# Dilated attention in a two-block transformer kernel: heads one at a time, or two at a time with the outputs turned

### What is the reference?

```python
def dilated_attention(h, w_in, w_out, rel_bias):
    proj = (h @ w_in).reshape(B, S, N_GROUPS, 3, H_A, DH_A)
    for g, (window, dilation) in enumerate(DILATED_GROUPS):   # (128,1) (512,4) (2048,16)
        ...
        # scores q.k * dh**-0.5 + bias by distance, masked to the window
        o, lse = dilated_group(proj[:, :, g, 0], proj[:, :, g, 1], proj[:, :, g, 2],
                               bias_g, dilation, radius)
        ...
    wts = jax.nn.softmax(jnp.stack(lses, axis=0), axis=0)
    o = jnp.einsum('gbsh,gbshd->bshd', wts, jnp.stack(outs, axis=0))
    return o.reshape(B, S, D_A) @ w_out
```

### What was edited?

Two heads (one in the upper 64 partitions, one in the lower) go through each step together, so there are 16 steps in place of 32. TensorE computes the scores alone, and alternates between the two heads. VectorE adds the bias in the same pass that takes the maximum, and writes the sum to SBUF. For that the queries are stored in reversed order within each half, so that the bias fits as it was loaded; the transposes of the probabilities go by the flipped identity and put the order right. VectorE normalises the probabilities before the transpose. ScalarE copies the transposed probabilities. In the value products the values are now the stationary operand, so that the output comes out turned, two heads into the two halves of the partitions; ScalarE copies it straight to `mT_2`, and the output projection waits for it block by block. The transposes of `yD` go.

```diff
-        mT_2 = row[:, :, :].rearrange("p a b -> p (a b)")[:, 0:KD * SEQ].rearrange("p (k t) -> p k t", k=KD)
         gu_low = work_all[:, 2048:2560].rearrange("p (a c) -> p a c", a=2)
         flatY = yR[:, :, :, :].rearrange("p a b c -> p (a b c)")
+        mT_2 = flatY[:, 0:KD * SEQ].rearrange("p (k t) -> p k t", k=KD)
         qR = flatY[:, 0:TT * 768].rearrange("p (t n) -> p t n", t=TT)
         kR = flatY[:, TT * 768:2 * TT * 768].rearrange("p (t n) -> p t n", t=TT)
...
         vec_2_sb = qkT[:, 0:2, :].rearrange("p a b -> p (a b)")
-        hankel_2 = flatM[:, 0:2560].rearrange("p (n c) -> p n c", n=4)
+        bias_2 = flatM[:, 0:2560].rearrange("p (n c) -> p n c", n=4)
         flip_2 = flatM[:, 2560:2688]
+        biased_2 = xn_flat[:, 0:1024].rearrange("p (b c) -> p b c", b=2)
         qkD = qkT[:, 0:12, :].rearrange("p (b n) t -> p b n t", b=2)
         vD = flatR[:, 0:1536].rearrange("p (b t n) -> p b t n", b=2, t=TT)
-        yD = flatY[:, 0:2048].rearrange("p (t n) -> p t n", t=TT)
         probs = work_all[:, 0:1024].rearrange("p (b c) -> p b c", b=2)
         probsT = work_all[:, 1024:2048].rearrange("p (b c) -> p b c", b=2)
...
@@ -457,15 +458,20 @@
 
             n, bank = (g - PIECES_DIL) % 8, ps[:, 6 + g % 2, :]
             b = ((g - PIECES_DIL) // 8) % 2
+            if n < 6 and n % 2:
+                return qkD[:, b, n, :], bank[:, 0:SEQ], 1.0
             if n < 6:
-                return qkD[:, b, n, :], bank[:, 0:SEQ], (HD ** -0.5 if n % 2 == 0 else 1.0)
+
+                q = qkD[:, b, n, :]
+                return (bass.AP(tensor=q.tensor, offset=q.offset + P - 1, ap=[q.ap[0], [P, 2], [-1, P]]),
+                        bank[:, 0:SEQ], HD ** -0.5)
             return vD[:, b, n - 6, :], bank[:, 0:A_COLS], n - 6
 
-        def dilated_turn_copy(g):
-
-            kp, bank = g - (PIECES_DIL + 64), ps[:, 6 + g % 2, :]
-            return (mT_2[:, 2 * kp:2 * kp + 2, :].rearrange("p k (j r) -> p k r j", r=4),
-                    bank.rearrange("p (k r j) -> p k r j", k=2, r=4), None)
+        def dilated_out(hp):
+
+
+            return (mT_2[:, hp, :].rearrange("p (j r) -> p r j", r=4),
+                    ps[:, 4 + hp % 2, 0:SEQ].rearrange("p (r j) -> p r j", r=4))
 
         def retention_copy(g):
...
@@ -1226,77 +1232,68 @@
                     if n in (2, 5, 7):
                         pending[0] += 1
 
-            def dilated_scores(d):
-                head, qt = d // 2, d % 2
-                hp, r = head // 2, slice(64 * (head % 2), 64 * (head % 2) + 64)
+            def dilated_scores(s):
+
+
+                hp, qt = s // 2, s % 2
                 b = hp % 2
-                if d % 4 == 0:
+                if qt == 0:
+                    pe.wait_ge(*piece_copied(PIECES_DIL + 8 * hp + 5))
+                if s:
+                    pe.wait_ge(biased_2_ready, 2 * s)
+                for g in range(N_GROUPS):
+                    for j in range(2):
+                        r = slice(64 * j, 64 * j + 64)
+                        q = qkD[r, b, 2 * g, qt * P:(qt + 1) * P]
+                        k = qkD[r, b, 2 * g + 1, :] if g == 0 else qkD[r, b, 2 * g + 1, qt * P:(qt + 1) * P]
+                        o = ps[:, j, 0:256] if g == 0 else ps[:, j, 128 * (g + 1):128 * (g + 2)]
+                        m = mm(o, q, k, True, True)
+                        if g == N_GROUPS - 1:
+                            m.then_inc(scores_2, 1)
+
+            def dilated_turn(s):
+
+
+                if s == 0:
+                    pe.wait_ge(flip_2_in, 16)
+                for j in range(2):
+                    pe.wait_ge(normed_2, 2 * s + j + 1)
+                    if s:
+                        pe.wait_ge(pT_2_ready, 2 * s)
+                    for n in range(4):
+                        last = pe.transpose(ps[:, 2 + j, n * P:(n + 1) * P], probs[:, j, n * P:(n + 1) * P], flip_2)
+                    last.then_inc(turned_2, 1)
+
+            def dilated_values(s):
+                hp, qt = s // 2, s % 2
+                b = hp % 2
+                if qt == 0:
                     for g in (PIECES_DIL + 8 * hp + 6, PIECES_DIL + 8 * hp + 7):
-                        s, v = piece_copied(g)
-                        pe.wait_ge(s, v)
-                if qt == 0:
-                    pe.wait_ge(hankel_2_in[head % 4], 64 * (head // 4 + 1))
-                if d == 0:
-                    pe.wait_ge(flip_2_in, 16)
-                if d >= 2:
-                    pe.wait_ge(exp_2_done, d - 1)
-                S = ps[:, d % 2, :]
-                x = hankel_2[:, head % 4, :]
-                first = 2 * (1 - qt) * 64
-                mm(S[:, 0:256], flip_2, x[:, first:first + 256], True, False, skip_group_check=True)
-                pe.matmul(S[:, 256:512], flip_2, x[:, 384:640], start=False, stop=False, skip_group_check=True)
-                for g in range(N_GROUPS):
-                    q = qkD[r, b, 2 * g, qt * P:(qt + 1) * P]
-                    k = qkD[r, b, 2 * g + 1, :] if g == 0 else qkD[r, b, 2 * g + 1, qt * P:(qt + 1) * P]
-                    o = S[:, 0:256] if g == 0 else S[:, 128 * (g + 1):128 * (g + 2)]
-                    last = pe.matmul(o, q, k, start=False, stop=True, skip_group_check=True)
-                last.then_inc(scores_2, 1)
-
-            def dilated_turn(d):
-                pe.wait_ge(exp_2_done, d + 1)
-                if d >= 2:
-                    pe.wait_ge(pT_2_ready, d - 1)
-                for n in range(4):
-                    last = pe.transpose(ps[:, 2 + d % 2, n * P:(n + 1) * P], probs[:, d % 2, n * P:(n + 1) * P], ident)
-                last.then_inc(turned_2, 1)
-
-            def dilated_values(d):
-                head, qt = d // 2, d % 2
-                b, o = (head // 2) % 2, 64 * (head % 2)
-                pe.wait_ge(pT_2_ready, d + 1)
-                if d >= 2:
-                    pe.wait_ge(stored_2, d - 1)
+                        pe.wait_ge(*piece_copied(g))
+                    if hp >= 2:
+                        pe.wait_ge(stored_2, hp - 1)
+                pe.wait_ge(pT_2_ready, 2 * s + 2)
                 for n, (g, kt) in enumerate(((0, 0), (0, 1), (1, qt), (2, qt))):
-                    last = pe.matmul(ps[:, 4 + d % 2, 0:64], probsT[:, d % 2, n * P:(n + 1) * P],
-                                     vD[:, b, kt, g * P + o:g * P + o + 64], start=n == 0, stop=n == 3)
+                    for j in range(2):
+                        last = pe.matmul(ps[64 * j:64 * j + 64, 4 + hp % 2, qt * P:(qt + 1) * P],
+                                         vD[:, b, kt, g * P + 64 * j:g * P + 64 * j + 64], probsT[:, j, n * P:(n + 1) * P],
+                                         start=n == 0, stop=n == 3, skip_group_check=True)
                 last.then_inc(out_2, 1)
 
             def dilated(c0, p):
                 dilated_pieces(c0, 0, range(8), p)
-                for s in range(NU2 + 2):
-                    hp = s // 4 + 1
+                for s in range(NS2 + 1):
+                    if s:
+                        dilated_turn(s - 1)
+                    if s < NS2:
+                        dilated_scores(s)
+                    hp = s // 2 + 1
                     if hp < 8:
-                        dilated_pieces(c0, hp, (2 * (s % 4), 2 * (s % 4) + 1), p)
-                    if s < NU2:
-                        dilated_scores(s)
-                    if 1 <= s <= NU2:
-                        dilated_turn(s - 1)
-                    if s >= 2:
-                        dilated_values(s - 2)
-                pe.wait_ge(stored_2, NU2)
-                for kp in range(4):
-                    g = PIECES_DIL + 64 + kp
-                    bank = piece_bank_2(g)
-                    for j in range(2):
-                        for tt in range(TT):
-                            k = 2 * kp + j
-                            last = pe.transpose(bank[:, j * SEQ + tt * P:j * SEQ + tt * P + P],
-                                                yD[:, tt, k * P:(k + 1) * P], ident)
-                    last.then_inc(piece_ready, 1)
-                for g in (PIECES_DIL + 66, PIECES_DIL + 67):
-                    s, v = piece_copied(g)
-                    pe.wait_ge(s, v)
-                out_project(c0 + 24, lambda k, tt: mT_2[:, k, tt * P:(tt + 1) * P], KD)
+                        dilated_pieces(c0, hp, range(4 * (s % 2), 4 * (s % 2) + 4), p)
...
@@ -1501,19 +1498,31 @@
                         act.wait_ge(perm_ready, 1)
                     copy_2(PIECES_DIL + n, dilated_copy)
                     done_dilated(n, take_high)
-                for d in range(NU2):
-                    if d // 4 + 1 < 8:
-                        for n in (2 * (d % 4), 2 * (d % 4) + 1):
-                            copy_2(PIECES_DIL + 8 * (d // 4 + 1) + n, dilated_copy)
-                            done_dilated(8 * (d // 4 + 1) + n, take_high)
-                    act.wait_ge(max_2_ready, d + 1)
-                    if d >= 2:
-                        act.wait_ge(turned_2, d - 1)
```

(167 more changed lines are left out.)

### Where does the old version spend its time?

The page is one execution under the profiler, slowest core; times in us unless marked ns, Lnnn a source line. Parts: engine busy times, 40 slices in busy tenths (PEclk is TensorE's granted clock), DMA queues, the critical chain, the costliest instruction groups (busy, mean ns, idle before and its releaser), DMA issues.

```text
span 3049.6 us, 41390 instructions
## 1 busy us (share of the span) xinstructions
PE 2886.1 (95%) x16646; PEld 2465.3 (81%) x16646; DVE 1803.4 (59%) x2719; ACT 1326.3 (43%) x1901; POOL 88.5 (3%) x135
## 2 busy tenths in 40 slices
PE   7999899999999979999999989999999998997998
PEld 6888788688788878878878889996887878883687
DVE  5665466466666536646666654443666665552566
ACT  4453344254544434425454443322545453441444
POOL 1000000000000000000010001110000000000000
PEclk9999899999999989999999999999999999998999
DMA  6544233445455423345555544333454544431453
GB/s 238 191 173 163 105 138 132 161 163 190 167 188 186 166 108 142 125 165 217 186 177 189 190 150 141 130 130 115 172 186 166 186 186 149 162 145 62 156 191 121
DMA packets 49043, 488.42 MB, mean 160 GB/s; under 512 B 6480, under 2 KB 6576, under 8 KB 10520
## 3 DMA queue, kind: packets, MB, share of 16 engines
q1 hardware_dynamic: 43192, 470.44, 41.8%
q0 software_dynamic: 5728, 16.25, 1.8%
HBM read 485.47 MB, written 1.19 MB: 160 GB/s over the span
## 4 chain that ended last, share of the span: by engine, by line
PE 85%; DVE 7%; ACT 4%; issue 2%; DMA 1%; POOL 0%; DVEq 0%; ACTq 0%; SPq 0%; POOLq 0%
PE ps L797 64%; PE ps L851 14%; ACT ring_hi L1416 2%; DVE ring_lo L1736 2%; PE ps L1252 1%; PE ps L813 1%; PE ps L1061 1%; PE ps L1270 1%; PE ps L1260 1%; DMA norm_g<-norm_gT_dram 1%; DVE ring_lo L1805 1%; PE ps L1247 0%; PE ps L1167 0%; ACT ring_hi L1464 0%; DMA ring<-stream_dram 0%
## 5 line engine op out<-in xcount | busy, mean ns | idle before, releaser
L797 PE MATMUL ps<-uT,ring_hi 128*128 128x512 f32 (+1 forms) x5536 | 1523.8, 347 | 20.9 <-DVE qkT L1854 7.1
L797 PE MATMUL ps<-uT,ring_lo 128*128 128x256 f32 x4176 | 1179.3, 282 | 0.0
L797 PEld LDWEIGHTS ps<-uT,ring_hi 128*128 128x128 f32 x5536 | 963.7, 192 | 171.4 <-issue 16.9
L797 PEld LDWEIGHTS ps<-uT,ring_lo 128*128 128x128 f32 x4176 | 797.8, 191 | 6.2
L1805 DVE TENSOR_TENSOR ring_lo<-ring,ring_hi 128x2048 fp32r<-128x2048 f32 x174 | 398.9, 2293 | 240.4 <-ACT ring_hi L1464 240.4
L1736 DVE TENSOR_TENSOR ring_lo<-ring,ring_hi 128x3072 fp32r<-128x3072 f32 (+1 forms) x100 | 297.3, 2974 | 325.9 <-ACT ring_hi L1416 325.9
L1416 ACT ACTIVATE ring_hi<-ring 128x3072 fp32r<-128x3072 f32 (+1 forms) x100 | 245.4, 2454 | 301.6 <-DMA ring<-stream_dram 154.4
L1464 ACT ACTIVATE ring_hi<-ring 128x2048 fp32r<-128x2048 f32 x174 | 330.7, 1901 | 0.0
L851 PE MATMUL ps<-ring_hi,hid_hi 128*128 128x512 f32 x704 | 276.9, 393 | 9.7 <-DVE hid_lo L1800 9.7
L797 PE MATMUL ps<-ring_hi,uT 128*128 128x384 f32 (+1 forms) x1024 | 264.7, 338 | 15.3 <-DVE ring_lo L1736 10.0
L851 PE MATMUL ps<-ring_lo,hid_hi 128*128 128x512 f32 x704 | 275.9, 392 | 0.0
(11 more groups left out here) (276 smaller groups left out, 2619.4 us busy)
## 6 DMA issues: line engine op xcount, KB each, us to landing
ring<-stream_dram SPq DMA_DIRECT2D x299, 1536.0 KB, 6.3
mlaT_all<-bias_vectors POOLq DMA_DIRECT2D x32, 96.0 KB, 2.8
bias<-gains_dram POOLq DMA_DIRECT2D x5, 512.0 KB, 7.5
yR<-bias_vectors POOLq DMA_DIRECT2D x1, 2048.0 KB, 10.6
mlaT_all<-bias_vectors POOLq DMA_DIRECT2D x32, 64.0 KB, 2.7
row<-ret_const_dram POOLq DMA_DIRECT2D x1, 1280.0 KB, 5.7
h<-x_rows_dram POOLq DMA_DIRECT2D x2, 512.0 KB, 11.6
yR<-gains_dram POOLq DMA_DIRECT2D x2, 512.0 KB, 9.9
```

Of the source, the lines that this page charges most:

```text
L797: m = pe.matmul(out_, lhsT, rhs, start=start, stop=stop, **kw)
```

### What were the times without the change?

| what | before |
|---|---|
| time, median of 3 runs | 3052.02 us (3051.53 to 3052.99) |
| the profiled execution's own time | 3051.32 us |
| its span | 3049.6 us |
| mean granted TensorE clock | 0.976 |
| busy share of TensorE, VectorE, ScalarE | 95%, 59%, 43% |
| share of TensorE in the chain that ended last | 85% |
| one VectorE pass over 128x512 from PSUM (L1790) | 691 ns |
| one ScalarE pass over 128x512 from PSUM (L1454) | 598 ns |

### Did it help?

The edit saved 1.6% of the run time.

The changed kernel takes 3002.61 us (median of four runs, 2999.97 to 3004.07), against 3052.47 us of the kernel before in the same measurement: 49.9 us less, a ratio of 0.9836 (95% interval 0.9821 to 0.9851). The forecast was 2998 us.

A forecast was written before the change was run, and what follows sets the result against it. TensorE was taken to bound the stage. Sixteen pairs at about 3.4 us in place of 6.84 save 55 us and the ends nearly cancel, so 3052 - 54 = 2998 us, between 2988 and 3016 us.

The forecast's parts named there:

- TensorE bounds the stage: In the stage of paired heads, TensorE sets the time: 3.42 us per step of one head and half the queries.
- The price of a pair before: TensorE time for two heads and half the queries in the old kernel: 6.84 us, sixteen times.
- the bias costs only VectorE's pass: In each pair, the bias matmuls leave TensorE, taking 2.02 us off it.
- the halves of the array work at the same time: Paired scores and values overlap on disjoint array halves: 2,048 columns take 1.1 to 1.2 us, for each alike.
- 3022 forecast for halves that do not overlap: Rival for paired scores and values: without overlap of the halves, about 3022 us; no separate chance given.
- few waits arise between pieces: Between projection pieces, VectorE near 60% busy and ScalarE below it should cause few waits; no size given.
- the ends nearly cancel: Stage end: some 4 us of output transposes and copies go, against two estimated waits of 2.5 us in the last steps.
- The strongest way to the other side: Weight splits ahead of a pair's copy or normalising stall TensorE 4 us in all sixteen steps: about 3060 us; slower 0.03.
- the price after: TensorE time for a pair of heads in the changed kernel: about 3.4 us.

### Why was the prediction right in its sum, and where it was not?

The main cause is TensorE time taken out of a stage that TensorE bounds: two heads and one half of the queries (a pair) took 6.66 us of it before and 3.13 us after, sixteen times, 56.5 us, of which the kernel kept 49.9. Of the 3.53 us, 1.92 are the bias matmuls, 1.06 the scores (2.14 to 1.08) and 0.59 the values (1.62 to 1.03); the transposes took 0.04 us more. With bias matmuls put back alone the kernel took 23.3 us more; with the two heads kept away from each other alone 26.1 us more.

- That TensorE bounds the stage was right. Its share of the chain that ended last was 85% before and 83% after, and the added bias matmuls, 27.7 us by rows, showed 23.3 us in the time.
- The price of a pair before, 6.84 us, was a little too high. It was read at the end of the stage, where no pieces of the heads' projections stand between the steps; between pieces a step took 3.33 us and not 3.42. In sixteen pairs that is 2.9 us.
- That the bias costs only VectorE's pass, 2.02 us of TensorE less for a pair, was right in kind; between pieces it was 1.92. The pass that adds the bias and takes the maximum took 0.69 us in place of the maximum's 0.69, and brought two short operations with it, 0.08 us to read the maximum out and 0.15 to negate it. The matmuls put back cost a little less than in the kernel before, 1.73 to 1.82 us, where they stood in one group of four and not two ahead of each head's scores; why they cost less was not tried.
- That the halves of the array work at the same time was right and under-priced. The forecast was 1.1 to 1.2 us for two heads' scores or values, and the sum used the upper end; they took 1.08 and 1.03. The paired values of the first block, 1,536 columns in 0.80 us, would have given 1.07 us for 2,048. (The 0.93 us set beside them for its scores is a modelled duration; from start to start they took 0.86.) A pair thus cost 3.13 us and not 3.4. With the heads kept apart the same blocks took 2.14 and 2.04 us, and the kernel about 3026 us. That is near the 3022 forecast for halves that do not overlap, but partly by chance: the values apart cost more than before, while waits that went and a clock that did not fall took up some 9 us.
- The turned values by themselves would have cost time: 2.04 us for two heads apart, against 1.62 before. They pay only because two of them share the array.
- The step that failed is that few waits arise between pieces. At the first step VectorE reached its bias pass behind a split of weights (the taking of the low part of a slot), TensorE waited 1.99 us, and the granted clock then stood at one half for 3.4 us: 3.7 us lost. Six more times the copy that frees a bank stood behind a split too, which lost 0.58 us each time, 3.5 us. With the first split of weights alone put behind the first pair's bias pass, the kernel took 2997.5 us, where 3000.8 us correspond to the change as it stands. That difference lies inside the interval of some 5 us, so the rows carry it: the wait was 0.34 us, the clock stayed up at the start, and the four pieces there took 12.2 us in place of 15.3.
- That the ends nearly cancel held inside the stage: the waits of the last two steps and the last copy, 4.3 us, were near the two of 2.5 us that were forecast, and 4.7 us went with the old transposes. The clock was not counted: it fell to one half at the end, and the last values and the projection ran 0.9 and 1.9 us longer.
- So the 4.6 us between forecast and result are errors that in part cancel, and that it is so small is partly luck. The pairs gained 56.5 us where 55 were forecast, the price before being too high by 2.9 us and the price after by 4.3. The rest lost 9.6 us (3.7 + 3.5 + 0.5 + 1.9) where 1 was forecast. That leaves 46.9 us of the 49.3 by which the profiled execution became shorter; 1.75 us more lie ahead of the stage, which began at 1797.63 us in place of 1799.38. This is not the change's, as with the later split it began at 1799.77. What remains, 0.6 us, is open.
- The strongest way to the other side, waits of 4 us in each of the sixteen steps, did not come: VectorE stayed at 60%, and made TensorE's matmuls wait more than 0.4 us only at the first pair and in the last two steps.

Why the clock fell at the end of the stage in the profiled execution of the change, and not in that of the kernel with the later split, which has the same waits there, stays open.

### What carries over to other kernels?

Two matmuls that each fill half the array should be issued in turns: here alternating gave both for the price of one, one block behind the other gave half of that, and other work between them gave nothing. A pass that an elementwise engine must make anyway (here the maximum) can take on an addition that TensorE did by matmul, if the data can be laid out for it. When a kernel is short of TensorE time, look at the first and the last unit of a pipelined stage by themselves: here an engine that served older work first held TensorE up for 1.99 us at the first unit, and the slower clock behind it cost about 1.5 us more.

### What did the runs show of the hardware that was not expected?

- Blocks on opposite halves overlap partly even without alternation: 1.61 us for the scores of two heads one behind the other, between 1.08 alternated and 2.14 kept apart; for the values 1.51, between 1.03 and 2.04.
- After an idle stretch of 1.99 us at the first pair the granted clock fell to one half for 3.4 us, in the changed kernel and in the one with the values of one head behind those of the other. Where the wait at this place was 1.45 us (scores of one head behind those of the other; heads kept apart) or 0.34 us (first split later), the clock stayed at 1.00.
- At the end of the stage the length of the waits does not tell the outcome. Waits of 1.6 and 1.5 us were followed by a drop to one half in the changed kernel and in the one with bias matmuls put back, and by none in the one with the later split. Waits of 1.09 and 0.98 us were followed by a drop in the kernel with the scores of one head behind those of the other, waits of 1.13 and 1.03 us by none in the one with the values so.
